# A hybrid decoder trunk: convolution steps beside projections, and far attention values summed by residue

### What is the reference?

```python
h = rms_norm(x, g_mix_pre[l])
a_val, a_gate, b_x, b_gate, q, k, v = jnp.split(h @ w_in[l], IN_SPLITS, axis=-1)
y_a = conformer_conv_mixer(a_val, a_gate, ...)   # u = a_val * sigmoid(a_gate); 31-tap causal depthwise conv; layer norm; silu
y_b = griffin_recurrent_mixer(b_x, b_gate, ...)  # 4-tap conv; gates r, i; linear recurrence along the sequence; * gelu(b_gate)
y_c = dilated_attention_mixer(q, k, v, cos, sin) # rope; 8 heads of 64; patterns (window, dilation):
                                                 # (128, 1), (512, 4), (2048, 16), merged by one common softmax
x = x + rms_norm(jnp.concatenate([y_a, y_b, y_c], -1) @ w_out[l], g_mix_post[l])
# then cross-attention into 256 memory tokens, and a gated ConvFFN (D_FF 2816)
# S = 2048, D = 1024, convolution and recurrence 256 channels each, attention 512
```

### What does the change do?

The far values get a PSUM tile of their own for each of the four far units: four residues of the sequence modulo 16, with 128 queries each, in 8 matmuls. VectorE copies each tile to a buffer FAR in SBUF. For blocks 0 to 2 of a pair GpSimd adds FAR to the near output after VectorE has copied that, for block 3 VectorE adds while it empties the tile. All 85 side steps are numbered through: the first 35 stand beside the projections of half 1 (from its fifth tile on), the other 50 are spread over the 80 units. The recurrence takes its four parts in another order (both channel groups of the first half, then of the second). In that half the banks 6 and 7 are held for the side steps. The denominators and the normalisation come two and three units later than before. V blocks have 4 slots instead of 5, and some buffers lie elsewhere.

```diff
+    def slots(h):
+        some = []
+        for g in range(2):
+            some += [("b_x", g, 2 * h + tq, 4 + g) for tq in range(2)] + [("b_gate", g, 2 * h + tq, 6 + g) for tq in range(2)]
+            for tq in range(2):
+                some += [("rope", (g, j), 2 * h + tq, 8 + 4 * g + j) for j in range(4)]
+                some += [("v", 8 * h + 4 * g + 2 * tq + j, 2 * h + tq, None) for j in range(2)]
+        for ch in range(2):
+            for tq in range(2):
+                some += [("a_gate", ch, 2 * h + tq, 2 + ch), ("a_val", ch, 2 * h + tq, ch)]
+        return some
+    STEPS_FROM, STEPS, LATE = 5, 85, 35
+    def steps_project(n):
+        return [n - STEPS_FROM] if n >= STEPS_FROM else []
+    def steps_mix(t):
+        at = [LATE + (STEPS - LATE) * i // 80 for i in (t, t + 1)]
+        return range(at[0], at[1]) if t < 80 else []
...
     def pe_project(pe, weave, l, h):
...
+        else:
+            bk.held.update({6: "steps", 7: "steps"})
+        for n, (name, i, tb, w) in enumerate(slots(h)):
...
+            if h:
+                for k in steps_project(n):
+                    pe_beside(pe, l, k)
...
+        bk.close_tile("steps")
...
     def act_project(act, weave, l, h):
...
+        for n, (name, i, tb, _) in enumerate(slots(h)):
+            if h and n < 10:
+                act_diag(act, l, n)
...
+                for k in steps_project(n):
+                    act_beside(act, l, k)
...
     def pe_values(pe, l, t):
...
         if pat == 2:
-            return
-        tile = ("o", l, p, m)
-        if pat == 0 and i == 0:
-            b, emptied = bk.open_tile(tile, 2, at=4)
-            for w in bk.due("pe", *emptied, ("v_in", l, p, 2), *[("pexp", l, v) for v in range(20 * p, 20 * p + 4)]):
-                pe.wait_ge(*w)
-            for r in range(16):
-                for hh in range(2):
-                    mm = pe.matmul(ps[4 + hh][:, r:TB:16], v_block(p, 2, r, hh), P2[:, r // 4, hh, 128 * (r % 4) + 32 * m:128 * (r % 4) + 32 * m + 32],
-                                   start=r == 0, stop=False)
...
+            tile = ("far", l, p, m)
+        else:
+            tile = ("o", l, p, m)
+        opened = pat == 2 or (pat == 0 and i == 0)
+        emptied = bk.open_tile(tile, 2, at=4)[1] if opened else []
+        for w in bk.due("pe", *emptied, ("v_in", l, p, pat), ("pexp", l, t)):
             pe.wait_ge(*w)
-        src, _ = p_tile(l, u)
-        parts = values_of(u)
+        parts = [(4 * m + j, slice(128 * j, 128 * j + 128)) for j in range(4)] if pat == 2 else values_of(u)
...
     def pe_mix(pe, l):
-        for t in range(NU + 5):
+        for t in range(NU + 7):
             if t < NU:
                 pe_scores(pe, l, t)
             if 2 <= t < NU + 2:
                 pe_values(pe, l, t - 2)
-            pe_beside(pe, l, t)
+            for k in steps_mix(t):
+                pe_beside(pe, l, k)
...
     def it_at(it):
-        return it // 2, it % 2
+        return it % 2, it // 2
...
-            if t - 3 in LAST:
-                act_den(act, l, *LAST[t - 3])
+            if t - 5 in LAST:
+                act_den(act, l, *LAST[t - 5])
...
     def dve_mix(dve, l):
...
+                if m < 3:
+                    dve.tensor_copy(out=OS[:, n % 2, :, :].rearrange("p a t -> p (a t)"), in_=pair(4)).then_inc(
+                        *bk.hit("o_out", ("o_out", l, p, m), ("emptied", tile)))
+                else:
+                    for hh in range(2):
+                        by_class = [x.rearrange("p (i r) -> p r i", r=16) for x in (OS[:, n % 2, hh, :], ps[4 + hh])]
+                        ins = dve.tensor_tensor(out=by_class[0], in0=by_class[1], in1=FAR[hh][:, :, 32 * m:32 * m + 32], op=ALU.add)
...
+    def dve_far(dve, l, p, g):
+        tile = ("far", l, p, g)
+        for w in bk.due("dve", ("full", tile), *([("o_sum", l, p - 1, m) for m in (2, 3)] if p else [])):
+            dve.wait_ge(*w)
+        for hh in range(2):
+            ins = dve.tensor_copy(out=FAR[hh][:, 4 * g:4 * g + 4, :].rearrange("p r i -> p (r i)"), in_=ps[4 + hh])
+        ins.then_inc(*bk.hit("far", ("far_out", l, p, g), ("emptied", tile)))
+    def pool_mix(pool, l):
+        for p in range(4):
+            for m in range(3):
+                for w in bk.due("pool", ("o_out", l, p, m), *[("far_out", l, p, g) for g in range(4)]):
+                    pool.wait_ge(*w)
+                for hh in range(2):
+                    o = OS[:, m % 2, hh, :].rearrange("p (i r) -> p r i", r=16)
+                    ins = pool.tensor_tensor(out=o, in0=o, in1=FAR[hh][:, :, 32 * m:32 * m + 32], op=ALU.add)
+                ins.then_inc(*bk.hit("o_sum", ("o_sum", l, p, m)))
```

More of the change, by code:

```diff
@@ L83, in open_tile @@
         b = self.next_bank if at is None else at
-        while at is None and b % banks or any(b + i in self.held for i in range(banks)):
+        while at is None and (b % banks or any(b + i in self.held for i in range(banks))):
             b = (b + 1) % 8
@@ L170, in program @@
     SQY, SQX, RS, WS = (sb[n] for n in ("SQY", "SQX", "RS", "WS"))
-    WV, VS, GW, CSN, RT, QT, KT, VR, PP, P2, OS, R2, CA = (
-        sb[n] for n in ("WV", "VS", "GW", "CSN", "RT", "QT", "KT", "VR", "PP", "P2", "OS", "R2", "CA"))
+    WV, VS, GW, CSN, RT, QT, KT, VR, PP, FAR, OS, R2, CA = (
+        sb[n] for n in ("WV", "VS", "GW", "CSN", "RT", "QT", "KT", "VR", "PP", "FAR", "OS", "R2", "CA"))
     UPB, STG, DGS, SGT, AC, BG, BX, UB, U, T1, T2, T3 = (sb[n] for n in ("UPB", "STG", "DGS", "SGT", "AC", "BG", "BX", "UB", "U", "T1", "T2", "T3"))
@@ L383, in pe_project @@
             weave.add(pe_stat_x(pe, (l, "mix_pre", 1)), 4)
[L384 to L391, removed]
-                weave.tick()
[L393 to L398, removed]
-        weave.finish()
[L401 to L405, removed]
+        else:
+            bk.held.update({6: "steps", 7: "steps"})
+        for n, (name, i, tb, w) in enumerate(slots(h)):
+            if name == "v":
+                pe_v(pe, l, i)
+            else:
+                tile = ("rope", l, i[0], tb, i[1] // 2, i[1] % 2) if name == "rope" else (name, l, i, tb)
+                pe_proj(pe, tile, ("in", l, h, w), h_rhs(tb), h_events(l, "mix_pre", tb), used=tb % 2 == 1)
+            if h:
+                for k in steps_project(n):
+                    pe_beside(pe, l, k)
+            elif name in ("v", "a_gate", "a_val"):
+                weave.tick()
+        weave.finish()
+        bk.close_tile("steps")
     def pe_v(pe, l, blk):
@@ L422, in act_project @@
             weave.add(act_pre(act, (l, "mix_pre", 1)), 2)
[L423 to L433, removed]
-            if h:
-                act_diag(act, l, i)
@@ L436, in act_project @@
[L436 to L444, removed]
+        else:
+            act_lambda(act, l)
@@ new lines, in act_project @@
+        for n, (name, i, tb, _) in enumerate(slots(h)):
+            if h and n < 10:
+                act_diag(act, l, n)
+            if name == "b_x":
+                act_b_x(act, l, i, tb)
+            elif name == "b_gate":
+                act_b_gate(act, l, i, tb)
+            elif name == "v":
+                act_v(act, l, i)
+            elif name == "a_gate":
+                act_a_gate(act, l, i, tb)
+            if h:
+                for k in steps_project(n):
+                    act_beside(act, l, k)
+            elif name in ("v", "a_gate"):
@@ L445, in act_project, with act_v @@
                 weave.tick()
         weave.finish()
[L448 to L462, removed]
+    def act_v(act, l, blk):
+        tile = ("v", l, blk)
+        for w in bk.due("act", ("full", tile), ("ones_v", l), *([("v_out", l, blk - 2)] if blk >= 2 else [])):
+            act.wait_ge(*w)
+        act.copy(out=VS[:, blk % 2, :, :].rearrange("p a (c d) -> p a c d", c=3)[:, :, 0:3:2, :],
+                 in_=ps[bk.bank(tile)].rearrange("p (a c d) -> p a c d", a=4, c=2)).then_inc(
+            *bk.hit("vs", ("v_staged", l, blk), ("emptied", tile)))
@@ new lines, in act_a_gate, with act_b_x @@
+    def act_a_gate(act, l, ch, tb):
+        tile = ("a_gate", l, ch, tb)
+        n = 4 * (tb // 2) + 2 * ch + tb % 2
+        before = [("glu", l, *glu_at(n - 2))] if n >= 2 else [("y_used", l - 1, "ffn_post", 1, 7)] if l else []
+        for w in bk.due("act", ("full", tile), *before):
+            act.wait_ge(*w)
+        act.activation(out=SGT[:, tb % 2, :], in_=ps[bk.bank(tile)], func=AF.Sigmoid).then_inc(
+            *bk.hit("glu_s", ("glu_s", l, ch, tb), ("emptied", tile)))
+    def act_b_x(act, l, ch, tb):
+        tile = ("b_x", l, ch, tb)
+        for w in bk.due("act", ("full", tile), *stored(l, 0)):
+            act.wait_ge(*w)
+        act.copy(out=BX[:, ch, 4 + tb * TB:4 + (tb + 1) * TB], in_=ps[bk.bank(tile)]).then_inc(
+            *bk.hit("bx", ("bx", l, ch, tb), ("emptied", tile)))
@@ L464, in act_diag, with act_b_gate @@
+    def act_b_gate(act, l, ch, tb):
+        tile = ("b_gate", l, ch, tb)
+        for w in bk.due("act", ("full", tile)):
```

(102 more changed lines are left out.)

21 lines of the change are left out of this document (12 added, 9 removed).

### What does the profiler show before the change?

How to read it: one execution, slowest core, us unless ns; L and a number is a source line. 1 busy time by engine, 2 the same in 40 slices (tenths; PEclk the granted TensorE clock), 3 DMA queues, 4 the chain that set the end, 5 groups by cost and what they waited for, 6 DMA issues and landing times.

```text
span 2436.4 us, 33703 instructions; the slowest of 8 cores (2422.5 to 2436.4 us)
## 1 busy us (share of the span) xinstructions
PE 2168.2 (89%) x11964; PEld 1026.3 (42%) x12192; DVE 1226.5 (50%) x1271; ACT 1245.2 (51%) x1705; POOL 464.6 (19%) x540
## 2 busy tenths in 40 slices
PE   2989888878999999989997998889889999998895
PEld 0434544443434444444443454444533444443342
DVE  1543443354337870798054534343435497349923
ACT  2235887755565641545223467785456555234421
POOL 1100000011103440345110100001200244224520
PEclk8999999998999999999998999999999999999998
DMA  9556111653324554456466641044623446535633
GB/s 201 109 105 130 40 40 41 163 83 56 58 39 70 76 85 65 82 96 118 77 122 128 114 112 34 20 141 80 100 35 44 65 70 92 77 57 104 110 56 99
DMA packets 139810, 206.83 MB, mean 85 GB/s; under 512 B 56192, under 2 KB 70784, under 8 KB 139648
## 3 DMA queue, kind: packets, MB, share of 16 engines
q0 software_dynamic: 72160, 122.52, 34.8%
q1 hardware_dynamic: 67488, 82.14, 11.2%
HBM read 295.63 MB, written 23.07 MB: 131 GB/s over the span
## 4 chain that ended last, share of the span: by engine, by line
PE 63%; DVE 10%; issue 10%; ACT 9%; DMA 5%; SPq 1%; POOL 1%; DVEq 0%; ACTq 0%; POOLq 0%
PE psum L322 26%; PE psum L1199 12%; PE psum L311 8%; DMA WS<-w_in 3%; PE psum L704 2%; PE psum L415 2%; PE psum L642 2%; PE psum L671 2%; DVE UU L1251 2%; DVE GT L1251 2%; PE psum L207 2%; PE psum L639 1%; DMA WS<-w_up 1%; ACT PP L740 1%; DVE XA L294 1%
## 5 line engine op out<-in xcount | busy, mean ns | idle before, releaser
L322 PE MATMUL psum<-HB,WS 128*128 128x512 bf16 x1631 | 365.7, 381 | 27.4 <-DVE UU L1248 21.1
L322 PE MATMUL psum<-HA,WS 128*128 128x512 bf16 x1632 | 362.0, 380 | 11.8 <-DMA WS<-w_up 3.6
L1199 PE MATMUL psum<-G,WD 128*128 128x512 bf16 x1380 | 307.0, 379 | 1.5
L361 ACT ACTIVATE SQY<-psum 128x1024 bf16<-128x1024 f32 x96 | 98.2, 1022 | 370.2 <-PE psum L1199 251.1
L1292 POOL TENSOR_TENSOR G<-GT,UU 128x1024 bf16<-128x1024 f32 x88 | 220.6, 2507 | 205.9 <-ACT GT L1224 94.3
L322 PEld LDWEIGHTS psum<-HB,WS 128*128 128x128 bf16 x1664 | 162.1, 98 | 227.9 <-issue 37.4
L322 PEld LDWEIGHTS psum<-HA,WS 128*128 128x128 bf16 x1664 | 161.9, 98 | 206.8 <-issue 13.9
L1199 PEld LDWEIGHTS psum<-G,WD 128*128 128x128 bf16 x1408 | 137.7, 98 | 166.2
L523 DVE TENSOR_TENSOR RT<-psum,CSN 128x512 f32<-128x512 f32 x128 | 81.0, 683 | 169.5 <-PE psum L311 168.5
L1214 ACT ACTIVATE GT<-psum,PAR 128x1024 f32<-128x1024 f32 x88 | 106.2, 1207 | 116.0 <-PE psum L322 73.5
L1251 DVE SCALAR_TENSOR_TENSOR GT<-psum,PAR,GT 128x1023 f32<-128x1023 f32 x88 | 112.7, 1281 | 93.3 <-ACT GT L1214 88.5
(11 more groups left out here) (150 smaller groups left out, 3176.8 us busy)
## 6 DMA issues: line engine op xcount, KB each, us to landing
WS<-w_up POOLq DMA_DIRECT2D x176, 256.0 KB, 4.0
WD<-w_dn POOLq DMA_DIRECT2D x64, 352.0 KB, 4.4
VR<-vd SPq DMA_DIRECT2D x24, 768.0 KB, 6.0
WS<-w_in POOLq DMA_DIRECT2D x64, 256.0 KB, 5.7
XA<-xT SPq DMA_DIRECT2D x16, 512.0 KB, 10.7
XB<-xT SPq DMA_DIRECT2D x16, 512.0 KB, 14.5
WS<-w_out POOLq DMA_DIRECT2D x32, 256.0 KB, 4.0
WS<-w_mkv POOLq DMA_DIRECT2D x32, 256.0 KB, 5.0
```

The source lines that it names most:

```text
L322: mm = pe.matmul(ps[b + tq], WS[:, s, kc, :], rhs(kc, tq), start=kc == 0, stop=kc == 7)
L361: act.activation(out=SQY[:, slot, :], in_=pair(bk.bank(tile)), func=AF.Square).then_inc(*bk.hit("sq", ("sq", nm, oc)))
L1199: mm = pe.matmul(ps[b + tq], WD[:, n % 3, i, :], G[:, gc, tbs(tq)], start=gc == 0, stop=gc == NGC - 1)
```

### How fast was the old version?

| quantity | before |
|---|---|
| time, median of 3 | 2436.21 us |
| profiled execution, time | 2437.89 us |
| its span, slowest core | 2436.4 us |
| TensorE matmul busy | 2168.2 us (89%) |
| VectorE busy | 1226.5 us (50%) |
| ScalarE busy | 1245.2 us (51%) |
| GpSimd busy | 464.6 us (19%) |
| share of the chain that ended last | TensorE 63%, VectorE 10%, issue 10%, ScalarE 9%, DMA 5% |
| one GpSimd tensor-tensor, 128x1024 | 2.507 us |
| one ScalarE table load (timeline, 114.64 us) | 1.28 us |

### What was predicted before the run?

TensorE was taken to bound the projections, and TensorE alternating with late ScalarE exponentials the mixing. Projections 114 plus mixing 191 gave 305 instead of 322 us per layer, 34 saved in two layers: 2402 us, between 2368 and 2428.

### Did it help?

Run time went up by 3.1%.

The changed kernel takes 2508.22 us (median of 4; 2505.73 to 2530.34), beside 2436.27 us before. That is 72 us slower by the medians; the ratio is 1.0313, with a 95% interval of 1.0283 to 1.0343. The forecast was 2402 us.

A forecast was written before the change was run, and what follows sets the result against it.

The forecast's parts named there:

- Half of the convolution, about 32 us of TensorE work, goes to the projections: Second half's projections: 35 of 85 side steps bring about 32 us of matmuls and 37 us of ScalarE work from mixing.
- The projections take about 114 us, with some table loads: Second half's projections: 106 us of TensorE work, 8 idle and some ScalarE table loads make about 114 us, instead of 82.
- Far values save 6 us of TensorE, and most of the 8.3 us of waits: Mixing: 512 matmuls in 20.0 us become 128 in about 14 us; most of 8.3 us waiting for the copy goes.
- VectorE can take 20 us of copies, since it is busy 99 of 240: Mixing: VectorE gets 20 us of far copies, which its 99 us busy of 240 can take.
- Mixing takes 191 us, with TensorE at 89%: Mixing: 170 us of TensorE, about 147 of ScalarE, spread evenly; TensorE at 89% instead of 87% gives 191 us.
- The counter-case: Shared far banks, denominators awaiting GpSimd: one us lost at 28 points per layer, plus projection table loads; near 2450; slower 0.09.

### Why was the prediction wrong?

The main cause of the 72 us is the new form of the far values, and in it the hand-over of their tiles to VectorE in mixing. With the far values put back to their old form, and the moved steps kept, the kernel took 2459 us instead of 2508: 49 of the 72 us are theirs. Mixing then took 203.1 us per layer instead of 226.1, and TensorE waited 5.3 us there for VectorE's copies instead of 25.7 us. The other 21 us or so are what the moved steps lose by themselves, mostly through ScalarE's table loads in the projections (loads of the function table that the next activation needs).

*Where the far values lose it.* About half of the 49 us comes without any moved step: with the far values alone the kernel took 2464 us, 26 us more than before. Mixing took 250.9 us per layer instead of 238.6, and TensorE idled 40 to 43 us in it instead of 28.2. TensorE's waits for VectorE's copies grew from 8.8 us to 14.6 us, its waits for the exponentials from 14.6 us to 20.9 us. The 6 us of matmuls that were saved do not show: on core 5 TensorE was busy for 209.6 us instead of 210.4, at a granted clock of 0.91 instead of 0.96. This half is read from the trace and not cut out by a run: the new order of the recurrence, the later denominators and the shared ring of probability buffers were in the same run, and which of them makes the exponentials late is not shown. GpSimd's additions of the far values to the near output are a small part at most: cut to a sixteenth, with the far values alone, they gave a ratio of 1.0088 instead of 1.0108, within the uncertainty.

The other half, some 25 us, is there only when both parts of the change are: the 50 steps that stay in mixing then fall so that VectorE's recurrence work stands in front of far copies. TensorE waits 2.6 us per layer for the copies of far tiles with the far values alone, and 16.3 us in the whole change, with one wait of 6.2 us behind a multiplication, the scan and a convolution tap. With the side steps kept off the far units these waits fell to 5.3 us and the time from 2508 to 2489 us. With the additions cut short in the whole change the time fell by 10 us, to 2499 us, while the waits for VectorE's copies hardly changed (24.6 against 25.7 us); by which way the additions cost this is open, and so is how far it overlaps with the 19 us.

*The steps of the prediction, one by one.*

- "Half of the convolution, about 32 us of TensorE work, goes to the projections": right; TensorE's busy time there rose by 34 us. Of ScalarE's work 26 us left mixing, not the 37 us that were counted.
- "The projections take about 114 us, with some table loads": the term was mis-sized. They took 122.5 us in the whole change and 124.2 us with the moved steps alone. The loads became 14 instead of 3 in that stretch, and 11 x 1.28 = 14.1 us of ScalarE went there, some of it in places where TensorE waits for the emptied bank. With the moved steps alone, and Sigmoid and Gelu replaced by Exp there, so that no load is left, the stretch took 112.7 us (TensorE's idle time 8.1 instead of 16.0 us), and the kernel's time was that of before (ratio 1.000, 0.996 to 1.004). The 114 us was right for a kernel without the switches.
- "Far values save 6 us of TensorE, and most of the 8.3 us of waits": the matmuls were right (64.0 us of all values with the new far values alone, where 51.0 + 19.4 us stood), the waits were wrong in sign. The prediction saw that the old far block waited for the output copy, and did not see that the new form has twice as many hand-overs through the same pair of banks: 4 far and 4 near tiles for each pair of heads where there were 4, and each needs VectorE at that moment. The waits for its copies became 14.6 us with the far values alone and 25.7 us in the whole change.
- "VectorE can take 20 us of copies, since it is busy 99 of 240": this is the step that failed: it put the price of the hand-overs at nothing. The copies did take 20.6 us. But a share of busy time says nothing of when a copy starts: VectorE runs its program in order, and a far copy of 1.28 us that was due behind 5 us of other work made TensorE stand for 6.20 us. In the whole change the waits for VectorE's copies rose by 16.9 us per layer, and TensorE's idle time in mixing by 16.7 us.
- "Mixing takes 191 us, with TensorE at 89%": it took 226.1 us with TensorE at 80%. With the moved steps alone it took 203.1 us at 89%: the share was right, the work was not, 180 us instead of 170. About 6 us of that is the old form of the far values; the other 4 us were not separated (the granted clock was 0.93, where 0.96 stood before).
- The counter-case named the shared banks, the denominators behind GpSimd and the table loads, and gave 2450 us for them and a chance of 0.09 of any slowdown. By its own sum, 28 us lost per layer, it would be 2458 us before any table load. The denominators were not it: ScalarE waited 1.2 us for GpSimd in mixing. The banks and the table loads were, with 72 us above before instead of 14.

*Moving work between two stages that TensorE bounds is no gain by itself.* The forecast took the idle time of mixing as something that an even spread would win back. With the table loads out of the way the moved steps ended at the time of before: 112.7 + 201.5 = 314.2 us per layer instead of 317.8. Mixing kept 21 us of idle time instead of 28: TensorE waited 14.2 us there for the exponentials, where it had waited 14.6 us before, with twice the convolution beside them.

The Trainium skill bears on the table loads: the page "ScalarE: Activation LUTs", section "Table sets: the hidden batching unit", advises to batch activations by table set, and lists a set that holds both exponential and logarithm, and another one for sigmoid. The traces agree: in the projections a load appears at each change between Sigmoid or Gelu and Exp or Ln, and none appears between Exp and Ln.

### What carries over to other kernels?

Before a PSUM tile gets an extra hand-over, look in the timeline at what stands ahead of the emptying copy in its engine's program at that moment; the engine's busy share does not tell it, and work beside it should be kept off those units. Before steps of one stage are interleaved with another, list the ScalarE functions of both in order: functions of different tables that alternate cost a load each, and TensorE can end up waiting for it. Where TensorE bounds both stages, moving its work from one to the other is worth only the idle time that it takes out of the two together.

### What did the runs show of the hardware that was not expected?

VectorE's operations with two inputs in SBUF grew much longer beside GpSimd's additions. The normalisation of 64x512 took 686 ns before, 1001 ns on average in the whole change, and 682 ns again with additions of 32 columns. In the whole change those that began during an addition took 1.19 to 1.95 us; those that began just before one, or met none, took about 0.68 us. It is mutual: nine of the 24 additions of the first layer took 1.53 to 1.54 us, and the other 15, of 1.73 to 2.52 us, all began while such an operation of VectorE ran. The Trainium skill's page "SBUF — State Buffer", section "Who interferes with whom", says that a VectorE instruction with two SBUF inputs contends with a GpSimd instruction that reads SBUF, and one with at most one such input, outside the fast two-port modes, does not. The traces agree with the first half. For the second they show little. The copies from PSUM kept their times (far tile 684 ns, output 1224 ns), but none of them ran beside an addition. Of the operations with one tile in SBUF, two that also read PSUM kept their 680 ns beside an addition; a scaling (`TENSOR_SCALAR`, 128x512) took 1773 ns instead of 546, and whether it ran in a two-port mode no trace tells.

GpSimd's addition of 128x512, with one operand read and written at a stride of 16 elements, took 1.53 us where it did not wait for VectorE, 1.79 us on average; half of the 2.507 us that a 128x1024 product took before would be 1.25 us.

The waits seem to cost more than their length: mixing's granted clock fell from 0.96 to 0.87 in the whole change, and the tile after the 2.13 us wait in the projections took 3.57 us instead of 1.89; between 235 and 245 us the granted clock was 0.72 on average, that is in part at 1.2 instead of 2.4 GHz.

A table load took 1.283 us in every run. The page "ScalarE: Activation LUTs" of the Trainium skill, section "What ACT_TABLE_LOAD costs", gives the same 1283 ns and a drain of about 1380 ns besides; here no such gap is seen: the cast ahead of one load ends at 238.29 us, the load begins at 238.31 us, and the next activation begins at 239.60 us.
